# LayerNorm rows of the first tile: spread by TensorE instead of a trip over DRAM, with z evictions respaced

**Trace summary.** How to read it: one execution, slowest core, us unless ns; L and a number is a source line. 1 busy time by engine, 2 the same in 40 slices (tenths; PEclk the granted TensorE clock), 3 DMA queues, 4 the chain that set the end, 5 groups by cost and what they waited for, 6 DMA issues and landing times.

```text
span 2171.9 us, 35558 instructions; the slowest of 8 cores (2164.4 to 2171.9 us)
## 1 busy us (share of the span) xinstructions
PE 2137.4 (98%) x11320; PEld 1087.0 (50%) x11320; DVE 1341.9 (62%) x1930; ACT 698.0 (32%) x1151; POOL 330.0 (15%) x433
## 2 busy tenths in 40 slices
PE   6999999999999999999999999999999989999998
PEld 3555454545454545444445555555555534444443
DVE  5876666656565656643334565666656548888873
ACT  5731111111111111112223233333333444555541
POOL 2410000000000000000100223333333301111112
PEclk9999999999999999999999999999999999999999
DMA  7817230305242301257993356565555476676544
GB/s 214 205 35 115 46 74 18 59 20 79 40 76 40 59 20 32 70 132 225 233 244 101 95 134 135 127 140 124 128 131 117 115 203 171 189 190 184 179 130 142
DMA packets 154986, 259.06 MB, mean 119 GB/s; under 512 B 11729, under 2 KB 114289, under 8 KB 152114
## 3 DMA queue, kind: packets, MB, share of 16 engines
q1 hardware_dynamic: 138130, 187.00, 31.1%
q0 software_dynamic: 16672, 69.77, 17.0%
HBM read 192.47 MB, written 88.24 MB: 129 GB/s over the span
## 4 chain that ended last, share of the span: by engine, by line
PE 94%; DMA 2%; DVE 1%; issue 1%; ACT 1%; SPq 0%; POOL 0%; DVEq 0%; ACTq 0%; POOLq 0%
PE D L343 41%; PE D L392 20%; PE D L362 11%; PE D L430 9%; PE D L460 8%; PE D L410 4%; DMA XS<-xin 1%; PE D L375 1%; PE D L329 1%; DMA Sd<-CA 0%; DMA MR<-Sd 0%; DVE CVB L841 0%; PE D L452 0%; ACT CVB L604 0%; POOL RS L974 0%
## 5 line engine op out<-in xcount | busy, mean ns | idle before, releaser
L343 PE MATMUL D<-HN,WA 128*128 128x512 bf16 (+2 forms) x4608 | 900.9, 358 | 1.4 <-ACT HN L533 1.4
L343 PEld LDWEIGHTS D<-HN,WA 128*128 128x128 bf16 x4608 | 450.7, 98 | 439.7 <-issue 5.6
L392 PE MATMUL D<-HN,WAB 128*128 128x460 bf16 (+4 forms) x2304 | 466.6, 357 | 0.8 <-DVE U L777 0.8
L392 PEld LDWEIGHTS D<-HN,WAB 128*128 128x128 bf16 x2304 | 224.8, 98 | 204.3 <-issue 1.5
L430 PE MATMUL D<-HN,WZ 128*128 128x512 bf16 x1024 | 228.0, 381 | 5.9 <-ACT SZB L599 5.9
L362 PE MATMUL D<-WOA,GT 128*128 128x512 bf16 (+1 forms) x1056 | 233.1, 379 | 0.0
L735 DVE SCALAR_TENSOR_TENSOR AA<-PC,PAR,AA 128x512 f32<-128x512 f32 (+2 forms) x288 | 200.4, 696 | 30.0
L726 DVE TENSOR_TENSOR PC<-D,XV 128x512 f32<-128x512 f32 (+2 forms) x144 | 91.5, 636 | 199.1 <-PE D L343 199.0
L777 DVE SCALAR_TENSOR_TENSOR U<-SG,D 128x460 bf16<-128x460 f32 (+3 forms) x144 | 91.0, 632 | 193.1 <-PE D L392 189.2
L1022 POOL TENSOR_TENSOR ACC<-ACC,CVS 128x1024 f32<-128x1024 f32 x64 | 152.4, 2381 | 360.0 <-DVE CVS L801 354.5
L553 ACT ACTIVATE SZA<-D 128x512 f32<-128x512 f32 (+2 forms) x144 | 79.5, 552 | 329.3 <-PE D L343 329.3
(11 more groups left out here) (84 smaller groups left out, 1625.4 us busy)
## 6 DMA issues: line engine op xcount, KB each, us to landing
CVd<-CVS SPq DMA_DIRECT2D x64, 512.0 KB, 3.8
CVB<-CVd SPq DMA_DIRECT2D x128, 256.0 KB, 3.8
UR<-U SPq DMA_DIRECT2D x256, 64.5 KB
XS<-xin SPq DMA_DIRECT2D x32, 512.0 KB, 5.9
XR<-xin SPq DMA_DIRECT2D x32, 512.0 KB, 6.3
H2d<-H SPq DMA_DIRECT2D x32, 512.0 KB, 7.2
OB<-H2d POOLq DMA_DIRECT2D x32, 512.0 KB, 4.8
out<-OB POOLq DMA_DIRECT2D x31, 512.0 KB, 4.9
```

What stands on the lines that cost most here:

```text
L343: ins = e.matmul(bank, lhsT=WA[j % 4][:, wi, kc, :], rhs=HN[:, kc, TOFF[t]:TOFF[t] + TLEN[t]], start=(kc == 0), stop=(kc == KC - 1))
L392: ins = e.matmul(bank, lhsT=WAB[j % 4][:, h, kc, :], rhs=b_view(j, t, HN[:, kc]), start=(kc == 0), stop=(kc == KC - 1))
```

**Starting point.**

| what | before |
|---|---|
| median of 3 runs (lowest, highest) | 2376.51 us (2174.03, 2528.01) |
| profiled execution: its own time, its span | 2172.94 us, 2171.9 us |
| spans of the eight cores | 2164.4 to 2171.9 us |
| TensorE busy | 2137.4 us, 98% |
| VectorE, ScalarE, GpSimd busy | 1341.9, 698.0, 330.0 us |
| chain that ended last | TensorE 94%, DMA 2%, VectorE 1%, issue 1%, ScalarE 1% |
| TensorE's idle time in front of the z projections (L430) | 5.9 us |
| VectorE's wait in front of its first L836, for the broadcast of the mean row | 20.2 us |
| scale (L836), shift (L841), gain and SiLU (L604), z eviction (L599): one each | 0.69, 0.69, 0.81, 0.57 us |

**Task.**

```python
def layernorm(x, g, b):                      # over the 2048 channels of a token
    mu = jnp.mean(x, axis=-1, keepdims=True)
    var = jnp.mean(jnp.square(x - mu), axis=-1, keepdims=True)
    return (x - mu) * lax.rsqrt(var + LN_EPS) * g + b

def mixer_short_conv(h, ...):                # layer 0
    bg, cg, xv, z = split(h @ w_in, 4)
    return (silu(z) * (bg * causal_dwconv(cg * xv, conv_w, conv_b))) @ w_out

def mixer_conformer_conv(h, ...):            # layer 1
    ua, ub, z = split(h @ w_in, 3)
    u = ua * sigmoid(ub)
    v = silu(layernorm(causal_dwconv(u, conv_w, conv_b), ln_g, ln_b))
    return (silu(z) * v) @ w_out

h = h + mixer(rmsnorm(h))                    # for both layers, then a last rmsnorm
```

**Patch.** For tile 0 the two rows no longer go over DRAM: a selector tile (`SEL`, ones in row p of column block p, built from the identity) is made early, and TensorE multiplies it with the rows `CB` and `CA` in four matmuls into two PSUM banks, after the fifth z projection of tile 1. VectorE copies the banks into `RSTD[0]` and `MR[0]`. `load_rs(0)` is gone; tiles 1 to 7 still go over DRAM, and the first eight loads of convolution values are issued one after the other with no wait for the stored rows between them. On ScalarE three z evictions of tile 1 instead of eight stand between `ln_root` and the first `va`; the remaining 27 (of tiles 1 and 2) are spread over 21 steps instead of 22 over 16. The evictions of tiles 3 to 7 and the residual steps get new places: groups 4.9 steps apart from step 32 (before: 5 from 30), the first four residual steps at 24, 26, 28, 30 (before: 22, 24, 25, 27), the later ones 4.9 apart from step 36 (before: 5 from 34).

```diff
+def slot_step(k):
+    return 32 + 49 * k // 10
 def post_at(k):
     if k < BLK2:
-        return [22, 24, 25, 27][k]
+        return 24 + 2 * k
     if k < BLK2 + ZMIX:
-        return 34 + 5 * (k - BLK2)
+        return slot_step(k - BLK2) + 4
     return NGT + 10 + k
+SZ_STEP = {slot_step(k) + m: (ZAHEAD + k // BLK2, BLK2 * (k % BLK2) + m) for k in range(ZMIX) for m in range(BLK2)}
...
+            def spread_rows():                                  # TensorE
+                e.wait_ge(s_sel, 1)
+                e.wait_ge(s_mr, 1)
+                for a, src in ((0, CB), (1, CA)):
+                    for p in range(2):
+                        ins = e.matmul(banks[cbank[2 + a]][:, p * QV:(p + 1) * QV], lhsT=SEL[0:PH, p, :], rhs=src[0:PH, :], start=True, stop=True)
+                    ins.then_inc(s_sp, 1)
...
                 if n == 0:                                      # out_b
+                if n == 1:
+                    e.wait_ge(s_rs0, 2)
...
                 zproj(1, j)
                 if j == 0:
                     ln_stats()
+                if j == 4:
+                    spread_rows()
...
-            for j in range(2, 10):                              # ScalarE
+            for j in range(2, 5):
                 szb(1, j)
-            ahead = [(1, j) for j in range(10, JC)] + [(2, j) for j in range(JC)]
+            ahead = [(1, j) for j in range(5, JC)] + [(2, j) for j in range(JC)]
             na = len(ahead)
             for n in range(NGT + GLAG):
                 if n < NGT:
                     va(*divmod(n, JC))
-                if n < JC:
-                    for i, j in ahead[na * n // JC:na * (n + 1) // JC]:
+                if n < 21:
+                    for i, j in ahead[na * n // 21:na * (n + 1) // 21]:
                         szb(i, j)
...
-                k, m = divmod(n - 30, 5)
-                if 0 <= k < ZMIX and m < BLK2:
-                    szb(ZAHEAD + k // BLK2, BLK2 * (k % BLK2) + m)
+                if n in SZ_STEP:
+                    szb(*SZ_STEP[n])
...
-                if j == 0:                                      # scale_b, VectorE
-                    e.wait_ge(d_rs[i % 2], 32 * (i // 2 + 1))
+                if n == 0:
+                    e.wait_ge(s_rs0, 2)
+                elif j == 0:
+                    e.wait_ge(d_rs[i % 2], 32 * ((i + 1) // 2))
...
             fold(0, 2)                                          # VectorE
+            e.wait_ge(s_u, NUB)
+            e.tensor_copy(out=SEL[0:PH], in_=SELC[0:PH, :].unsqueeze(2).to_broadcast([PH, 2, 128])).then_inc(s_sel, 1)
             ln_finish()
+            for a, dst in ((0, RSTD), (1, MR)):
+                e.wait_ge(s_sp, a + 1)
+                e.tensor_copy(out=dst[0][:].rearrange("a p q -> a (p q)"), in_=banks[cbank[2 + a]]).then_inc(s_rs0, 1)
...
             for n in range(4):                                  # loads, SyncE
                 load_cv(n)
-            e.wait_ge(d_sd, 32)
-            load_rs(0)
             for n in range(4, NCV):
                 load_cv(n)
+            e.wait_ge(d_sd, 32)
             load_rs(1)
```

More of the change, by code:

```diff
@@ L205, in build_nc @@
         OB = [at(f"OB{i}", [D], F32, o) for i, o in enumerate((172832, 164640, 168736))]
+        SELC = at("SELC", [2], F32, 201664)
+        SEL = at("SEL", [2, 128], F32, 176928)
         JK3 = at("JK3", [D], BF16, 176928)
@@ L291, in build_nc @@
         s_mr = sem("s_mr")
+        s_sel = sem("s_sel")
+        s_sp = sem("s_sp")
+        s_rs0 = sem("s_rs0")
         s_nr = sem("s_nr")
@@ L891, in dve_program @@
             e.tensor_copy(out=IDB[:], in_=IDF[:])
+            e.tensor_copy(out=SELC[:], in_=IDF[:, 0:2])
             e.tensor_reduce(out=E8[:], in_=IDF[:].rearrange("a (p c) -> a c p", c=8), axis=mybir.AxisListType.X, op=ALU.add)
```

**Effect.** New time over old: 0.9981, so close to no change.

| what | before | after |
|---|---|---|
| median of 23 runs (lowest, highest) | 2173.96 us (2171.67, 2528.01) | 2170.74 us (2168.22, 2510.38) |
| after over before, with 95% interval | | 0.9981 [0.9972, 0.9990] |
| profiled execution: its own time; the span of its slowest core | 2172.94; 2171.9 us (core 7) | 2170.34; 2169.3 us (core 5) |

The interval is taken from undisturbed executions alone; in microseconds it is 4.1 (2.2 to 6.1) less. The change is a small gain, clear of the noise.

A forecast was written before the change was run, and what follows sets the result against it. TensorE, busy 98% of the span, was taken to bound the kernel. Won: 4.3 us of the stop, 1.5 of clock, 1.8 of later waits; spent: 2.1; sum 5.5 us, from 2174.0 to 2168.5. Predicted 2169 us, between 2161 and 2178.

The forecast's parts named there:

- The step that failed: First output block of tile 1: TensorE waits 0.54 and 1.22 us for VectorE's gates because VectorE started late.
- The term of 1.8 us: First output block of tile 1: TensorE's later waits for VectorE's gates are won, 1.8 us.
- The stop: TensorE's 5.95 us idle before a z projection of tile 1 shrinks to about 1.6 us; 4.3 us won.
- The clock: Half-speed clock in the 4.10 us after TensorE's idle time costs some 2.0 us; 1.5 us of it won.
- The selector matmuls: Four new TensorE matmuls among tile 1's z projections cost 2.1 us.
- The strongest way to the other side: Four further value loads delay the first by 6 us or more; TensorE stops as long as before: 2177 us.

**Why the prediction was right in direction and size, and wrong about one cause.**

The forecast was 2169 us (2161 to 2178), 5.5 us under before; measured were 2170.74 us, with a ratio of 0.9981 [0.9972, 0.9990], 4.1 us (2.2 to 6.1) less.

**The main cause of the outcome.** Neither half of the change gains alone. With the rows spread by TensorE but all old places of evictions and residual steps, the kernel took 0.9993 [0.9983, 1.0002] of before; with the new places but the rows still over DRAM 1.0033 [1.0020, 1.0047]; with both 0.9981. About half of the gain lies behind the first output matmul: from there to the end the mean core took 367.93 us before and 365.87 after, because TensorE no longer waits 0.5 and 1.2 us for VectorE's gates in the first output block of tile 1. That stretch took 365.9 us in all four kernels that spread the z evictions over 21 steps, even with the trip over DRAM, and 367.9 to 368.8 in all four that spread them over 16, even with no trip. What the spread of the rows does is pay for another of the new places, three evictions instead of eight ahead of the first gain-and-SiLU, with which TensorE comes to a blocked bank five projections sooner. With the trip, the stretch from the statistics' matmuls to the first output matmul grew from 58.5 to 69.6 us by this; with the rows spread it was 58.0. This place earned nothing itself: with eight evictions ahead again and all else as changed there was no stop on any core, no wait for gates, and the kernel took 0.9979 [0.9968, 0.9989]. The old trip with eight evictions ahead and the rest over 21 steps was not run, so it is open whether the new places need the spread of the rows at all.

**The step that failed** is the reason given for the gates, that TensorE waits for them "as VectorE started late". VectorE starts 9 us earlier on the slowest core of the kernel after the change (1758.96, before 1767.91), but with the rows spread and the old places it started at 1758.13 and the gates cost 2.1 us, and with the weights' load moved and nothing else it started at 1761.27 and they cost 1.8 us. What sets them is ScalarE's order: each z eviction waits for TensorE's projection, and the gain-and-SiLU steps behind it, on which VectorE's gates wait, are held with it. With the evictions spread over 16 steps VectorE had done 16 gates when TensorE came to the first output matmul, on every core of four kernels; over 21 steps 20 or 21, on every core of four others, and there the waits are gone. An earlier start only makes VectorE wait longer for ScalarE: 9.1 us up to the 17th gate on a core with the rows spread and the old places, 5.1 us before. The term of 1.8 us came out by luck, as the change moved those places too. No run changed the 16 steps to 21 by itself; the places of the later groups moved with them. The sum leaves little for these: five steps of 1.8 us are 9 us, VectorE gives back 2.4 us waiting for the first output block and 0.5 us for ScalarE, and the last gate of tile 1 starts 6.3 us earlier after the first output matmul (36.0 against 42.3 us). The first four residual places are not it: moved alone they left 0.8 us of the gates and brought a new wait of 1.2 us for a residual.

**The stop** was followed correctly: not gone but moved, from the trip to the landing of the first values, and earlier by five projections. Forecast was a landing 19.0 us after issue and a stop of 1.6 us; on the slowest core it landed after 20.1 us and the stop was 3.0. But the term was mis-sized: 4.3 us were booked from one core, the page's, which had the longest stop of all (5.9). In the two profiled executions the mean core's stop went from 2.76 to 1.03 us, 1.7 us, and after the change another core is the slowest, with a stop of its own. Where cores differ, the gain of the slowest core is not that core's own gain.

**The clock**, slow for a while after a stop, was booked with 1.5 us won. On the mean core, what is left of that stretch when the stop and the bare 54.6 us (its length in a run without stop or selector matmuls; 56.6 with the latter) are taken off is 1.2 us before and 0.4 after: 0.8 won. The slowest core after the change still paid: its 184 projection matmuls after the stop took 41.56 us, on a core with a short stop 39.87.

**The selector matmuls** were forecast at 2.1 us; the same stretch is 2.03 us longer with them (54.56 and 56.59 us in two kernels with no stop). They gave back most of what stop and clock had won: 1.7 + 0.8 - 2.0 leaves the 0.5 us that the stretch fell on the mean core.

**The strongest way to the other side**, four further value loads delaying the first one by 6 us, did not come: 20.1 us against 19.0. What held the first values was the 4 MB load of the output weights ahead of them in the same queue. With that load cut up and issued behind them the first value landed after 4.3 us and the changed kernel had no stop on any core. The same move alone in the kernel before, with trip and old places, took 0.9975 [0.9965, 0.9985] of before, no slower than the change: the trip was slow because of the traffic that it met (its two 16 KB stores took 8.4 and 9.6 us, without that load 1.7 each). The Trainium skill, page "DMA: Bandwidth & Descriptors", section "Queues, rings and completion order", says that descriptors of a ring are taken in order and that each DMA engine serves its rings in turn; the traces agree, the first value loads on SyncE's queue landing after a median of 4.9 us without the weights ahead, and the stores on GpSimd's queue being slowed with them.

**What to carry to other kernels.**

When a small transfer is late, look first at what else is in the DMA engines at that time: moving a 4 MB load (issued at 1732.8, first used at 1803.9 us) did here as much as computing the transfer away. A head start is worth nothing to an engine that is paced by another: VectorE began up to 10 us sooner and had done the same 16 gates, so look for what sets the pace. When an in-order engine serves two customers, moving work of one behind the other shortens the reach of a third engine, so price the two moves together and each alone. And book a gain on the slowest core only after looking at all cores: the stop taken from the page was twice the mean of its execution.

**What the runs showed of the hardware that was not expected.**

The clock's fall after a stop is not a matter of the stop's length alone. Before the change, the 144 projection matmuls after a stop took 31.24 us on the cores with stops of 0.9 to 1.4 us and 32.7 to 33.1 on those with 2.1 to 5.9; after it, a core with a stop of 2.15 us shows 39.87 us for 184, the same as one with 1.48 (a stop of 2.97: 41.56). With only the four residual places moved, a core with a stop of 2.91 us took 31.24 us for the 144, one with 2.62 us 32.93. With the rows spread and the old places two waits of 0.9 and 1.2 us, with 0.6 us of matmuls between them, were followed on two of eight cores by 8.76 us for 32 matmuls that take 7.07. On one of these (core 4, in 10 us from just before the end of the second wait) the granted clock is

```profile
1842.00:1852.00 10.00, 9.60 (x36) 4.08 (x38) 9.28 (x15) 5.29 (x9) 1.99 (x3) 0.83 0.63 157
```

that is, part of it at half clock, while the other six cores, with the same waits, kept the full one, granted 1.00 from 1842 to 1852 us (their time from the first output matmul to the end is 368.2 to 368.6 us, of these two 369.9 and 370.2). The Trainium skill, page "TensorE: Matmul & The Clock Gate", section "Part 1: The HAM clock gate (the "warmup" mystery)", gives two levels, 2.4 GHz and 1.2 GHz; the traces agree, 1.00 granted in the 23 us ahead of the longest stop before the change and 0.52 in the 4.1 us behind it.
